# Merging the first stages of a decoder layer, loading cross attention's weights during latent attention, and scattering rows by pairs

## The diff under test

Angle tables and the scaled input weights are made in one stage, `prepare`, and with them the memory keys and values, which go to device memory and are read back in cross attention. The memory weights are now cast by the loading DMA, and the memory norm's gain is multiplied into the transposed memory tokens instead of into the weights. Three tiles hold the input weights on the other side of the on-chip memory; cross attention's query and output weights take their place after the projection stage. The query weights are loaded through four staging pieces that lie in the output weights' tile, and scaled on VectorE between the output tiles of latent attention; the output weights are loaded by GpSimd's queue from the output tile 12 on. The last four slices of latent attention's own output weights are scaled on VectorE ahead of the first output tile instead of ahead of the stage. The routing group's scatters are spread over four steps, two scatters in each.

```diff
@@ -135,7 +135,7 @@
         for a in list(late):
             out.append((a[0], a[1]))
             a[1] += 1
-            if a[1] == 24:
+            if a[1] == 23 + group:
                 late.remove(a)
...
-        def load_scaled(jobs, stage, tag):
...
+        wsa = es.enter_context(ExitStack())
+
+        def right(name, shape, dt, stack):
+            return stack.enter_context(nc.sbuf_tensor("s_" + name, list(shape), dt, side="right"))
+
+        w_all = right("w_all", [128, 8, 2496], BF16, wsa)
+        w_uq, w_ukv = right("w_uq", [128, 2, 768], BF16, wsa), right("w_ukv", [128, 1024], BF16, wsa)
...
+        def prepare():
...
+                jobs = ([(w_all[:, c, :], w_in_d[:, c, :], g_attn[:, c:c + 1], 2496) for c in range(8)]
+                        + [(w_uq[:, c, :], w_uq_d[:, c, :], g_qn[:, c:c + 1], 768) for c in range(2)]
+                        + [(w_ukv[:], w_ukv_d[:, :], g_kvn[:, 0:1], 1024)])
...
+                def pr_sp():
+                    def weights(n):
+                        if n >= 4:
+                            sp.wait_ge(*scaled[n % 4](n // 4))
+                        sp.dma_start(out=stage[n % 4][:, 0:jobs[n][3]], in_=jobs[n][1]).then_inc(*w_ld[n % 4].up(16))
+
+                    def table(c):
+                        sp.wait_ge(*sn(c + 1))
+                        sp.dma_start(out=tab_d[:, c * TC:(c + 1) * TC, 0:128], in_=sc[:]).then_inc(*d_t.up(16))
+
+                    def table_gained(c):
+                        sp.wait_ge(*mm_(4 * c + 4))
+                        sp.dma_start(out=tab_d[:, c * TC:(c + 1) * TC, 128:384], in_=ml[:].rearrange("p t n d -> p t (n d)")).then_inc(*d_m.up(16))
+
+                    for t_, src in ((g_attn, g_attn_d[:, :]), (g_qn, g_qn_d[:, :]), (g_kvn, g_kvn_d[:, :]), (g_mem, g_mem_d[:, :]),
+                                    (ckg, ckg_d.partition_broadcast(128))):
+                        sp.dma_start(out=t_[:], in_=src).then_inc(*g_ld.up(16))
+                    for mt in range(2):
+                        sp.dma_start(out=m_f[mt][:], in_=mem_d[rows(mt), :]).then_inc(*d_mem.up(16))
+                    for n in range(4):
+                        weights(n)
+                    table(0)
+                    weights(4)
+                    weights(5)
+                    table_gained(0)
+                    weights(6)
+                    table(1)
+                    weights(7)
+                    table_gained(1)
+                    weights(8)
+                    table(2)
+                    weights(9)
+                    table_gained(2)
+                    weights(10)
+                    table(3)
+                    table_gained(3)
+                    sp.wait_ge(*B.empty(("kcT", 1)))
+                    sp.dma_start(out=kc_d[:, :], in_=KcT[:].rearrange("p h c m -> p (h c m)")).then_inc(*d_kv.up(16))
+                    sp.wait_ge(*B.empty(("mkv", 1, 3)))
+                    sp.dma_start(out=vc_d[:, :], in_=Vc[:].rearrange("p m h d -> p (m h d)")).then_inc(*d_kv.up(16))
+                    for s in (d_t, d_m, d_kv):
+                        sp.wait_ge(*s.all())
...
+                def pr_dve():
...
+                    def key_squares(mt):
+                        dve.wait_ge(*B.empty(("mkv", mt, 1)))
+                        dve.wait_ge(*kcs.all())
+                        dve.tensor_tensor(out=kc_sq[:], in0=kc_f[mt][:], in1=kc_f[mt][:], op=ALU.mult).then_inc(*kcs.up())
+                        dve.wait_ge(*kcs.all())
+                        dve.tensor_reduce(out=sm[mt][:, 4:8], in_=kc_sq[:], axis=AX.X, op=ALU.add).then_inc(*kcs.up())
+                        dve.wait_ge(*kcs.all())
+                        dve.tensor_scalar(out=sm[mt][:, 12:16], in0=sm[mt][:, 4:8], scalar1=1.0 / 256, scalar2=EPS, op0=ALU.mult, op1=ALU.add).then_inc(*kms.up())
+
+                    def keys(mt):
...
+                    angles(0)
+                    dve.wait_ge(*g_ld.all())
+                    mean_square(0)
+                    mean_square(1)
+                    scale(0)
+                    transposed(0)
+                    transposed(1)
+                    scale(2)
+                    angles(1)
+                    scale(4)
+                    angles(2)
+                    scale(6)
+                    angles(3)
+                    key_squares(0)
+                    key_squares(1)
+                    scale(8)
+                    keys(0)
+                    scale(10)
+                    keys(1)
+                    keys_out(0)
+                    keys_out(1)
...
+                    def mem_kv(mt):
+                        act.wait_ge(*mrs(mt + 1))
+                        act.wait_ge(*vc_mk(1))
+                        for n in range(4):
+                            key = ("mkv", mt, n)
+                            bv = B[key][:].rearrange("p (h d) -> p h d", h=2)
+                            to = kc_f[mt][:, 2 * n:2 * n + 2, :] if n < 2 else Vc[:, mt, 2 * n - 4:2 * n - 2, 0:256]
+                            act.wait_ge(*B.full(key))
+                            act.activation(out=to, in_=bv, func=AF.Copy, scale=sm[mt][:, 1:2]).then_inc(*B.empties(key))
+
+                    mem_square(0)
+                    mem_square(1)
+                    act.wait_ge(*g_ld.all())
+                    sines(0)
+                    scale(1)
+                    scale(3)
+                    sines(1)
+                    scale(5)
+                    sines(2)
+                    scale(7)
+                    mem_kv(0)
+                    mem_kv(1)
+                    sines(3)
+                    scale(9)
...
+                    for c in range(8):
+                        pool.dma_start(out=cw_kv[:, c, :], in_=cw_kv_d[:, c, :]).then_inc(*kv_ld.up(16))
+                    pool.memset(Vc[:], 1.0).then_inc(*vc_mk.up())
+                    pool.wait_ge(*d_mem(32))
+                    for mt in range(2):
+                        pool.tensor_copy(out=m_b[mt][:], in_=m_f[mt][:]).then_inc(*mbr.up())
+                    pool.wait_ge(*gm.all())
+                    gained(0)
+                    for mt in range(2):
+                        pool.wait_ge(*mms(mt + 1))
+                        pool.tensor_tensor(out=sm[mt][:, 1:2], in0=sm[mt][:, 2:3], in1=mhalf[:, 0:1], op=ALU.pow).then_inc(*mrs.up())
+                    gained(1)
+                    gained(2)
+                    for mt in range(2):
+                        pool.wait_ge(*kms(mt + 1))
+                        pool.tensor_tensor(out=sm[mt][:, 8:12], in0=sm[mt][:, 12:16], in1=mhalf[:, 0:4], op=ALU.pow).then_inc(*krs.up())
+                    gained(3)
...
+                def pr_pe():
...
+                    for mt in range(2):
+                        pe.wait_ge(*B.empty(("mT", mt)))
+                        pe.wait_ge(*kv_ld.all())
+                        for n in range(4):
+                            key = ("mkv", mt, n)
+                            if B.again(key):
+                                pe.wait_ge(*B.free(key))
+                            for c in range(8):
+                                mm = pe.matmul(B[key][:], lhsT=m_T[mt][:, c, :], rhs=cw_kv[:, c, n * 512:(n + 1) * 512], start=(c == 0), stop=(c == 7))
+                            mm.then_inc(*B.fills(key))
...
-                with ExitStack() as ws:
-                    stage = [sb("stage1_%d" % i, [128, 2496], F32, ws) for i in range(4)]
-                    g_attn, g_qn, g_kvn = sb("g_attn", [128, 8], F32, ws), sb("g_qn", [128, 2], F32, ws), sb("g_kvn", [128, 1], F32, ws)
-                    g_ld, v_mk, g_mk = sigs.new("gains"), sigs.new("vaug_ones"), sigs.new("gqk")
-                    for t_, src in ((g_attn, g_attn_d), (g_qn, g_qn_d), (g_kvn, g_kvn_d)):
-                        sp.dma_start(out=t_[:], in_=src[:, :]).then_inc(*g_ld.up(16))
-                    act.wait_ge(*g_ld.all())
-                    dve.wait_ge(*g_ld.all())
-                    pool.memset(Vaug[:, :, :, 128:129], 1.0).then_inc(*v_mk.up())
-                    pool.tensor_tensor(out=gqk[:], in0=gq[:, 0:128], in1=gk[:, 0:128], op=ALU.mult).then_inc(*g_mk.up())
-                    load_scaled([(w_all[:, c, :], w_in_d[:, c, :], g_attn[:, c:c + 1], 2496) for c in range(8)]
-                                + [(w_uq[:, c, :], w_uq_d[:, c, :], g_qn[:, c:c + 1], 768) for c in range(2)]
-                                + [(w_ukv[:], w_ukv_d[:, :], g_kvn[:, 0:1], 1024)], stage, "p1")
-                    join()
...
@@ -847,22 +1035,22 @@
                 w_out = p2("w_out", [128, 8, 1024], BF16)
                 QT = p2("QT", [128, 4, 6, 128], BF16, 2)
                 d_q = sigs.new("q_in", 2)
-                w_ld, wo_ld = sigs.new("gain_ret"), sigs.soft("w_out")
+                w_ld, wo_sc, wo_ld = sigs.new("gain_ret"), sigs.new("w_out_scaled"), sigs.soft("w_out")
                 gn = p2("gn", [128, 4])
-                stage = p2("stage2_", [128, 1024], F32, 4)
```

(143 more changed lines are left out.)

251 lines of the change are left out of this document (80 added, 171 removed).

## What the kernel has to compute

```python
h = rms_norm(x, attn_norm_g[l])
proj = h @ w_in[l]                                   # (1024, 2496)
c_q, c_kv, k_pe, rq, rk, rv, rg = jnp.split(proj, split_points, axis=-1)
a_out = mla_group(c_q, c_kv, k_pe, positions, ...)   # rotary angles from positions
r_out = retention_group(rq, rk, rv, rg, positions, ret_gn_g[l])
x = x + jnp.concatenate([a_out, r_out], axis=-1) @ w_out[l]
hc = rms_norm(x, cross_norm_g[l])
m = rms_norm(mem, mem_norm_g[l])                     # (256, 1024)
x = x + memory_cross_attention(hc, m, cross_w_q[l], cross_w_kv[l], cross_q_qk_g[l],
                               cross_k_qk_g[l], cross_w_o[l])
hm = rms_norm(x, moe_norm_g[l])
x = x + hierarchical_moe(hm, ...)                    # group top-1, expert top-2

def memory_cross_attention(h, m, w_q, w_kv, q_qk_g, k_qk_g, w_o):
    q = rms_norm((h @ w_q).reshape(B, S, CROSS_HEADS, CROSS_HEAD_DIM), q_qk_g)
    kv = m @ w_kv
    k = rms_norm(kv[..., :D_MODEL].reshape(B, M, CROSS_HEADS, CROSS_HEAD_DIM), k_qk_g)
    v = kv[..., D_MODEL:].reshape(B, M, CROSS_HEADS, CROSS_HEAD_DIM)
    ...
```

## Where the time went without the edit

| | before |
|---|---|
| median of 3 runs | 2844.23 us (2828.63 to 2942.93) |
| profiled execution, its own time | 2826.16 us |
| its span, slowest of 8 cores | 2824.6 us (2798.2 to 2824.6) |
| PE busy | 1824.6 us (65%) |
| DVE busy | 1191.5 us (42%) |
| ACT busy | 1190.8 us (42%) |
| POOL busy | 888.7 us (31%) |
| DMA bytes | 418.74 MB, mean 148 GB/s |

### Profiler output for the unedited kernel

The page is one execution under the profiler, slowest core; times in us unless marked ns, Lnnn a source line. Parts: engine busy times, 40 slices in busy tenths (PEclk is TensorE's granted clock), DMA queues, the critical chain, the costliest instruction groups (busy, mean ns, idle before and its releaser), DMA issues.

```text
span 2824.6 us, 45986 instructions; the slowest of 8 cores (2798.2 to 2824.6 us)
## 1 busy us (share of the span) xinstructions
PE 1824.6 (65%) x12561; PEld 1047.7 (37%) x12561; DVE 1191.5 (42%) x3322; ACT 1190.8 (42%) x2425; POOL 888.7 (31%) x986
## 2 busy tenths in 40 slices
PE   0377777777299999994058778668771788878000
PEld 0144333333155555551025445445441344434000
DVE  5266666666332211111136655555653232323334
ACT  0356555655256677770124333333320444434000
POOL 4166566656200000001012232233222344443432
PEclk9998899999599999997579888879885899999555
DMA  4744444443465433324614254245232977887999
GB/s 121 211 95 99 101 100 95 100 99 74 114 168 132 117 98 87 74 63 100 193 56 105 62 119 112 72 101 142 74 97 83 314 275 278 292 297 259 306 321 324
DMA packets 138291, 418.74 MB, mean 148 GB/s; under 512 B 26423, under 2 KB 51639, under 8 KB 132416
## 3 DMA queue, kind: packets, MB, share of 16 engines
q0 software_dynamic: 56000, 185.67, 27.5%
q1 hardware_dynamic: 68224, 179.80, 19.2%
q10 hardware_dynamic: 13824, 50.34, 4.8%
HBM read 446.11 MB, written 184.55 MB: 223 GB/s over the span
## 4 chain that ended last, share of the span: by engine, by line
PE 35%; DMA 18%; DVE 17%; issue 12%; ACT 7%; POOL 6%; POOLq 1%; ACTq 1%; DVEq 1%; SPq 1%; another core or an unknown queue 0%; PEldq 0%
DMA s_xrow<-xs_s,s_xidx 7%; DMA s_y<-ys_s,s_pos 6%; PE bank L996 5%; PE bank L1021 4%; PE bank L982 4%; PE bank L1809 4%; PE bank L983 3%; PE bank L463 3%; PE bank L1408 3%; PE bank L1824 2%; PE bank L1367 2%; DVE s_qc_b L1529 1%; DVE s_sm L1520 1%; DVE s_junk3d L1518 1%; PE bank L1422 1%
## 5 line engine op out<-in xcount | busy, mean ns | idle before, releaser
L1033 ACT ACTIVATE s_PTt<-bank,s_rsk 128x512 bf16<-128x512 f32 (+1 forms) x576 | 354.3, 651 | 155.1 <-DVE s_x2t L1072 79.8
L463 PE MATMUL bank<-s_w_all,s_xT 128*128 128x512 bf16 (+1 forms) x1280 | 323.5, 413 | 26.1 <-ACT s_xT L551 21.4
L996 PE MATMUL bank<-s_Vaug,s_PTt 128*128 128x129 bf16 x2112 | 220.9, 221 | 25.9 <-ACT s_PTt L1033 25.6
L982 PE MATMUL bank<-s_QT,s_KTn 128*128 128x512 bf16 (+1 forms) x576 | 209.6, 364 | 39.9 <-DVE s_KTr L868 39.8
L996 PEld LDWEIGHTS bank<-s_Vaug,s_PTt 128*128 128x128 bf16 x2112 | 162.7, 98 | 146.5 <-issue 41.1
L1809 PE MATMUL bank<-s_wall,s_XsT 128*128 128x512 bf16 x768 | 206.1, 417 | 4.0 <-ACT s_XsT L1835 3.3
L463 PEld LDWEIGHTS bank<-s_w_all,s_xT 128*128 128x128 bf16 x1280 | 131.9, 106 | 202.7 <-issue 98.6
L1907 DVE TENSOR_TENSOR s_hid<-bank,s_sa 128x256 bf16<-128x256 f32 x96 | 40.8, 425 | 303.7 <-ACT s_sa L1840 257.8
L1835 ACT COPY s_XsT<-bank 128x1024 bf16<-128x1024 bf16 x96 | 97.4, 1015 | 151.2 <-PE bank L1801 120.9
L1754 POOL DMA_INDIRECT s_wall<-ewb_all,s_widx x96 | 95.7, 997 | 197.3 <-PE bank L1824 182.1
L1367 PE MATMUL bank<-s_cw_q,s_hcT 128*128 128x512 bf16 x512 | 146.8, 451 | 11.7 <-DVE s_rq L1492 9.6
(11 more groups left out here) (342 smaller groups left out, 4040.7 us busy)
## 6 DMA issues: line engine op xcount, KB each, us to landing
ys_s<-s_yt SPq DMA_DIRECT2D x96, 512.0 KB
s_xt<-x SPq DMA_DIRECT2D x32, 512.0 KB, 3.5
ewb_all<-ew_g POOLq DMA_DIRECT2D x32, 512.0 KB, 7.5
ewb_all<-ew_u POOLq DMA_DIRECT2D x32, 512.0 KB, 7.5
ewb_all<-ew_d POOLq DMA_DIRECT2D x32, 512.0 KB, 7.5
s_x2t<-x SPq DMA_DIRECT2D x32, 512.0 KB, 4.0
x_s<-s_x2t ACTq DMA_DIRECT2D x32, 512.0 KB, 6.9
s_x3t<-x_s SPq DMA_DIRECT2D x32, 512.0 KB, 6.3
```

The costliest lines, as they stand in the source:

```text
L463: mm = pe.matmul(B[key][:, 0:n], lhsT=xT[b][:, c, :], rhs=w_all[:, c, a:a + n], start=(c == 0), stop=(c == 7))
L982: pe.matmul(sv, lhsT=KTn[:, h, ks], rhs=q[:, r0:4, h, :], start=True, stop=False)
L996: mm = pe.matmul(B[key][:, 0:129], lhsT=pt[:, (s - r0) * 128:(s - r0 + 1) * 128], rhs=Vaug[:, j, h, :], start=(j == 0), stop=(j == 4 * i + s))
L1033: act.activation(out=PTt[m % 4][:, 0:n], in_=B[key][:, 0:n], func=AF.Exp, scale=rsk[:, j, h:h + 1]).then_inc(*B.empties(key))
```

## Measured

The edit saved 5.7% of the run time.

| | before | after |
|---|---|---|
| median | 2840.28 us (2828.63 to 2942.93, 4 runs) | 2674.95 us (2670.42 to 2680.52, 4 runs) |
| ratio, 95% interval | | 0.9432 [0.9393, 0.9471] |
| span of the profiled execution, slowest core | 2824.6 us | 2668.8 us |
| PE busy | 1824.6 us | 1821.4 us |
| DMA bytes | 418.74 MB | 418.23 MB |

The kernel became 165 us shorter with the same matmuls and nearly the same bytes. The medians include one slower execution of the kernel before, without which its median is 2836.34 us and the difference 161 us; the ratio leaves it out. In the 40 slices of the page before, TensorE stands at 4, 0 and 5 tenths in slices 19 to 21, so the gap ahead of cross attention lies one slice later than was read there.

The account below looks back on a forecast made before the run. Bound by loading and joins, not arithmetic, and in cross attention by the latency of each tile's chain through GpSimd. 128 + 22 - 2 + 0 + 20 = 168 us off 2826 to 2844 us gives about 2667 us, range 2630 to 2705.

Parts of the forecast that it names:

- The stretch ahead of cross attention: Cross attention's preamble: 131 us of weight loading and memory keys and values leave the path, less about 3 us; net 128.
- Latent attention's start: Latent attention's preamble: without staged weights in front, copy, memset (under 5 us) and query load leave about 7 us; 22 saved.
- The work beside latent attention: Beside latent attention: eight scalings of new weights on VectorE and added transfers run where DMA has room; 2 us charged.
- The first stage: Merged tables, input and memory weights: 98 us full DMA, about 103 us expected again; zero, 12 better to 15 worse.
- The scatters: Cross attention: pairs shorten GpSimd's block of eight, which delays VectorE's power step, to a quarter; 20 us saved, 8 to 35.
- The other side: Merged first stage's fixed queue order costs 100 us, inline weight waits in attention another 130: 2900 us; slower given 0.01.

## Looking back

### Why the prediction held, and which of its terms were off

The forecast was 2667 us, 168 us less than before; the kernel takes 2674.95 us, 165 us less by the medians. The main cause is the work that stood between latent attention and cross attention: loading and scaling the query weights, then loading the memory weights and making keys and values, all with TensorE waiting for most of it. It took 125.4 us as a mean over the cores (131.2 us on the profiled one) and is 0.0 us now.

Point by point:

- **The stretch ahead of cross attention, forecast 131 us off the path less 3 us for loads that follow the first tile: right in its cause.** It is 125.4 us as a mean over the cores; the forecast read core 1, which has the longest. With the query and output weights loaded ahead of cross attention again, 32.5 us appeared there. With the memory keys and values made there again, 54.0 us appeared, and the first stage went from 112.9 to 79.5 us. The old code took 41.5 and 83.9 us for the same two parts. So of the 125 us some 32 + 21 = 53 were won by moving the work alone. Some 39 us, 9 of the first part and 30 of the second, went because another way of doing it came with the move (no seven constants in front of the first scaling, memory weights cast by the transfer, the gain multiplied into the tokens; these were not tried one by one). The remaining 33 us, of the memory part, are still paid, in the first stage. The forecast counted none of this apart.
- **Latent attention's start, forecast 22 us: 18 us.** The step was right, its size was off twice. The forecast took the stretch before from core 1, 29.4 us, where the mean is 26.6 us. And it counted copy and memset as under 5 us: on six cores the copy on VectorE took 4.65 us instead of 1.22, because GpSimd's memset now ran at the same time, and the memset behind it another 3.47 us.
- **The work beside latent attention, charged 2 us: too small to be measured here.** Without the loads of the query and output weights beside it, latent attention took 552.9 us; with them 552.4 to 559.2 us in the six kernels whose code there is the same.
- **The first stage, forecast unchanged, from 12 us better to 15 us worse: 10.9 us worse.** This is the term that missed most, and it failed in its step: the forecast added up DMA work and took the sum for the length. Its sum of 98 us was also counted wrong. It holds some 11 us of the projection stage that followed, as its window ran on to 115 us where the stage ended at 103 us; the right sum is 58 + 29 = 87 us, and the stage moves 114 x 0.82 = 93 us, 6 us more for a reason that no run shows. That 98 lies near 93 is luck. Without the memory part the stage fell by 30 us with 29 us less of DMA work. The rest of the length is some 20 us in which the DMA engines are idle, 15 of them behind 77 us. The first table write, issued at 22 us, landed only at 57.8 us, when the memory weights were complete (8 to 15 us after its issue where no memory weights moved), and each next table piece waited for the write of the one before; so the last pieces were made one behind another when most loads were done. With two buffers for the table pieces the stage shortened to 107.3 us at the same 93 us of DMA work. With the table writes on a queue of their own it lengthened to 125.6 us, since the memory weights then arrived at 77.4 us instead of 56.5 us and the first table write at 77.7 us.
- **The scatters, forecast 20 us: 28 us.** The mechanism was right. With the eight scatters of a group in one block again and all else new, cross attention took 706.0 us instead of 678.4 us, and TensorE's longest wait for the normalised query was 10.9 us instead of 6.0 us. The net shortening of that stage is 21.5 us, so about 6 us are lost again, where the forecast had charged 3 us. The loss arises at the start: the ninth tile starts 119.5 us after the first where it was 114.7 us, and 115.0 us in the run that made keys and values just ahead of cross attention and did not read them back.
- **The other side, 2900 us by queues that chain loads, sines and memory products in the first stage, 100 us, and by waits for weights inside attention, 130 us: it did not happen.** Its first half exists, but it costs 11 us; of the other half nothing above the spread of the runs was seen.

By the stages of the two profiled executions the kernel became 158 us shorter, as a mean over the cores, where the medians of all runs give 165 us. Against the 168 us of the forecast the stages have 11 us less from the first stage, 4 us less from latent attention's start and 3 us less from the stretch ahead of cross attention. They have 3 us more from a shorter projection, which nothing had been forecast for and no run explains, 3 us more from latent attention, and 1.5 us more from the stage with the scatters. So 18 us of misses stand against 8 us on the other side, and the total is nearer to the forecast than its terms are; that much of it is luck.

### What to carry to other kernels

Work for which TensorE waits is won in full only where its new place has room. The weights loaded beside latent attention cost nothing that could be measured for the 32 us that they had held, but the memory part, put into a stage that already lives on DMA, cost 30 us there for 29 us of DMA work. When stages are merged, the sum of their DMA work is a floor and not a length; waits came on top, here 20 us on 93. Cut the windows of such a sum at the stage's own first and last transfer. A small write that a chain hangs on can take as long as the bulk loads that move beside it, 36 us here where it took 3 us alone; a buffer more takes it off the chain, and a queue of its own did not. Before freeing a queue that holds bulk loads back, ask which load the longest chain hangs on.

### What the runs showed of the hardware

VectorE's copy of a 64x4096 bf16 tile took 1.22 us with GpSimd idle in the kernel before:

```profile
758.79 1.22 DVE L866 COPY s_KTo<-s_KTr 64x4096 bf16<-64x4096 bf16 x1
```

In the new kernel GpSimd's memset of the other half of that tile starts 0.06 to 0.07 us after it, and one of the two is long on every core. On six cores the copy took 4.65 us and the memset 3.50 us, on the other two the copy 1.22 us and the memset 4.60 us. The long one takes about the sum of the two, not the longer: 1.22 + 3.50 = 4.72 us. The Trainium skill, "SBUF — State Buffer", section "Terms", says that VectorE and GpSimd arbitrate for a shared pair of ports that is held for a full instruction, the loser being blocked; both pairs of durations agree. Where the copy lost, TensorE's first matmul came 9.5 us after the query load, where it won 6.1 and 6.5 us.

A write issued earlier need not land earlier. The first table write left at 22 us in both cases; it landed 35.8 us later from the load queue and 56.1 us later from ScalarE's queue, and 3.3 us after its issue in the kernel before, where no weights moved beside it. The Trainium skill, "DMA: Bandwidth & Descriptors", section "Queues, rings and completion order", says that each DMA engine takes the queues that have work in turn, a packet at a time. A third busy queue would by that take from the memory weights' share; their arrival at 77.4 us instead of 56.5 us agrees, though no run here separates it from the input weights simply being issued earlier.
